# Layer norms of a two-block network taken one token tile at a time

**Profile.** How to read it: one execution, slowest core, us unless ns; L and a number is a source line. 1 busy time by engine, 2 the same in 40 slices (tenths; PEclk the granted TensorE clock), 3 DMA queues, 4 the chain that set the end, 5 groups by cost and what they waited for, 6 DMA issues and landing times.

```text
span 1873.5 us, 29128 instructions
## 1 busy us (share of the span) xinstructions
PE 1640.4 (88%) x11508; PEld 1368.6 (73%) x11508; DVE 735.2 (39%) x1567; ACT 681.0 (36%) x1173; POOL 795.4 (42%) x332
## 2 busy tenths in 40 slices
PE   5987899997987999869988887989799888879896
PEld 5867655447767655439978887988599788879884
DVE  5354311116445111144863345124458533441243
ACT  2433211113442211114356533544343555335442
POOL 2512000005212000016755465878677444658784
PEclk9987899998978999989999898999899998989998
DMA  7214799993207799993533244545444332445450
GB/s 242 86 68 190 307 421 420 420 421 141 106 23 319 314 421 420 422 382 136 174 119 113 91 136 169 193 149 198 157 148 168 113 113 90 164 163 180 158 180 23
DMA packets 55926, 386.87 MB, mean 206 GB/s; under 512 B 6256, under 2 KB 7664, under 8 KB 10480
## 3 DMA queue, kind: packets, MB, share of 16 engines
q1 hardware_dynamic: 55792, 385.01, 54.4%
HBM read 383.94 MB, written 1.05 MB: 205 GB/s over the span
## 4 chain that ended last, share of the span: by engine, by line
PE 65%; DVE 11%; PEld 8%; ACT 5%; issue 4%; DVEq 4%; DMA 2%; POOL 1%; ACTq 1%; PEldq 1%; SPq 0%
PE ps_a L861 10%; PE ps_a L501 7%; PE ps_a L502 7%; PE ps_a L503 7%; PE ps_o L885 6%; PE ps_v L501 5%; PE ps_v L503 4%; PE ps_v L502 4%; PE ps_o L615 3%; PEld ps_v L501 3%; PEld ps_v L503 3%; PEld ps_v L502 2%; DVE ps_o L1853 2%; DMA slabs<-in_w_gate 2%; ACT r L1110 1%
## 5 line engine op out<-in xcount | busy, mean ns | idle before, releaser
L1997 POOL TENSOR_TENSOR w_lo<-slabs,w_hi 128x1024 fp32r<-128x1024 f32 x328 | 795.2, 2432 | 1055.0 <-ACT w_hi L1071 1053.7
L1071 ACT CAST w_hi<-slabs 128x1024 fp32r<-128x1024 f32 x328 | 341.0, 1045 | 374.4 <-PE ps_v L503 262.8
L501 PE MATMUL ps_a<-xT_hi,w_hi 128*128 128x256 f32 (+1 forms) x1360 | 391.9, 288 | 5.9 <-POOL w_lo L1997 5.9
L502 PE MATMUL ps_a<-xT_lo,w_hi 128*128 128x256 f32 (+1 forms) x1360 | 386.6, 284 | 0.0
L503 PE MATMUL ps_a<-xT_hi,w_lo 128*128 128x256 f32 (+1 forms) x1360 | 386.4, 284 | 0.0
L501 PE MATMUL ps_v<-w_hi,xT_hi 128*128 128x256 f32 (+2 forms) x768 | 255.6, 333 | 42.2 <-DVE xT_lo L1418 19.5
L501 PEld LDWEIGHTS ps_a<-xT_hi,w_hi 128*128 128x128 f32 (+1 forms) x1360 | 262.8, 193 | 10.1 <-POOL w_lo L1997 6.7
L502 PEld LDWEIGHTS ps_a<-xT_lo,w_hi 128*128 128x128 f32 (+1 forms) x1360 | 262.5, 193 | 1.5 <-issue 1.4
L503 PEld LDWEIGHTS ps_a<-xT_hi,w_lo 128*128 128x128 f32 (+1 forms) x1360 | 262.2, 193 | 0.0
L502 PE MATMUL ps_v<-w_lo,xT_hi 128*128 128x256 f32 (+2 forms) x768 | 252.7, 329 | 0.0
L503 PE MATMUL ps_v<-w_hi,xT_lo 128*128 128x256 f32 (+2 forms) x768 | 252.5, 329 | 0.0
(11 more groups left out here) (258 smaller groups left out, 2397.1 us busy)
## 6 DMA issues: line engine op xcount, KB each, us to landing
slabs<-in_weights SPq DMA_DIRECT2D x162, 1024.0 KB, 4.9
r<-in_w_gate SPq DMA_DIRECT2D x32, 1024.0 KB, 15.5
r<-in_w_up SPq DMA_DIRECT2D x32, 1024.0 KB, 16.9
slabs<-in_w_up SPq DMA_DIRECT2D x28, 1024.0 KB, 18.4
r<-in_w_down SPq DMA_DIRECT2D x28, 1024.0 KB, 18.4
slabs<-in_w_down SPq DMA_DIRECT2D x24, 1024.0 KB, 18.2
slabs<-in_w_gate SPq DMA_DIRECT2D x20, 1024.0 KB, 18.0
w_places<-in_w_gate SPq DMA_DIRECT2D x8, 1024.0 KB, 14.3
```

The costliest lines, as they stand in the source:

```text
L501: mm(o, w[0], y[0], start=start, stop=False, skip_group_check=True)
L502: mm(o, w[0], y[1], start=False, stop=False, skip_group_check=True)
L1071: nc.scalar.copy(w_hi[:, j % STAGES, 0:n].rearrange("p (k n) -> p k n", n=src.shape[2]), src).then_inc(hi_ready, 1)
L1997: nc.gpsimd.tensor_tensor(lo, src, hi.bitcast(F32), ALU.subtract).then_inc(lo_ready, 1)
```

**Starting point.**

| | us |
|---|---|
| time, median of 3 runs | 1879.26 (1876.64 to 1880.0) |
| the profiled execution's own time | 1875.93 |
| its span in the trace | 1873.5 |
| TensorE matmul busy | 1640.4 (88%) |
| GpSimd busy | 795.4 (42%) |
| VectorE busy | 735.2 (39%) |
| ScalarE busy | 681.0 (36%) |
| TensorE's share of the chain that ended last | 65% |
| VectorE's share of that chain | 11% |

**Computes.**

```python
def layer_norm(x, g, b):
    mu = mean(x, -1); var = mean(square(x - mu), -1)
    return (x - mu) * rsqrt(var + 1e-5) * g + b

for l in range(2):
    u = x @ w_in[l]
    ...                                   # convolution, two attentions, gates: m
    x = layer_norm(ALPHA * x + m @ w_o[l], ln1_g[l], ln1_b[l])
    h = square(relu(x @ w_ff1[l] + b_ff1[l]))
    x = layer_norm(ALPHA * x + h @ w_ff2[l] + b_ff2[l], ln2_g[l], ln2_b[l])
```

**Change tried.** The last slab of w_o is multiplied for the first token tile over all of its depth and then for the second, and so is the last slab of w_ff2. VectorE adds and norms the first tile's part while the second is multiplied, as far as the centring; then comes one inverse root for both tiles, and each tile is scaled and signalled by itself. The transposes of x take the first tile as soon as it is signalled. GpSimd's low part of the first half slab behind a norm waits for both tiles' signals. The inverse root, which every norm of the kernel uses, is one cubic round of four steps and one Newton round of three, behind the first guess. The result is stored by one DMA for each tile.

```diff
...
@@ -469,6 +472,23 @@
                     last.then_inc(v_full, 1)
                     turn_banks.append((nv.n, bank))
                     split_pair[k0 // 2 + b] = n_lo.up()
+
+            def turn_split_x():
+
+                banks = [bank_v() for _ in range(4)]
+                for t in range(TT):
+                    pe.wait_ge(xs_ready, n_xs.up())
+                    for b in range(4):
+                        for kk in range(2):
+                            k = 2 * b + kk
+                            last = nc.tensor.transpose(banks[b][:, kk * SEQ + t * P:kk * SEQ + (t + 1) * P],
+                                                       x[:, t, k * P:(k + 1) * P], ident)
+                        if t == TT - 1:
+                            last.then_inc(v_full, 1)
+                for b in range(4):
+                    turn_banks.append((nv.n - 3 + b, banks[b]))
+                    split_pair[b] = n_lo.up()
+                normed_for[len(slab_halves)] = n_xs.n
 
             split_pair = {}
 
@@ -546,6 +566,19 @@
                     else:
                         last.then_inc(half_read, 1)
                         done(half_read, nread.up())
+
+            def tokens_by_tile():
+
+                split_slab(KD, 256, False)
+                w = [half_weights(KD // 2, 256) for _ in range(2)]
+                for t in range(TT):
+                    bank = bank_v()
+                    for k in range(KD):
+                        last = mm3(bank[:, 0:256], both(xT, ALL, k, slice(t * P, (t + 1) * P)),
+                                   both(w[k // (KD // 2)], ALL, k % (KD // 2), ALL), k == 0, k == KD - 1)
+                    last.then_inc(v_full, 1)
+                done(v_full, nv.n)
+                slab_halves[nhalf.n - 2][2] = (v_full, nv.n)
 
             def output_slabs():
 
...
@@ -1005,9 +1038,10 @@
                     features(v_full, 4, 512, 4 * (i // 2))
                 for i in range(4):
                     split_pair[i] = n_lo.up()
-                for _ in range(4):
+                for _ in range(3):
                     tokens()
-                turn_split(x, KD)
+                tokens_by_tile()
+                turn_split_x()
                 for _ in range(16):
                     features(a_full)
 
@@ -1015,20 +1049,30 @@
                 for i in range(16):
                     split_slab(2, D, False)
                     pe.wait_ge(xT_lo, n_lo.up())
+                    if i == 15:
+                        w = [half_weights(1, D) for _ in range(2)]
+                        for t in range(TT):
+                            for k in range(2):
+                                for n in range(2):
+                                    last = mm3(banks[2 * t + n], both(xT, ALL, 2 * (i % 4) + k, slice(t * P, (t + 1) * P)),
+                                               both(w[k], ALL, 0, slice(n * BANK, (n + 1) * BANK)), False, k == 1)
+                                    if k:
+                                        last.then_inc(v_full, 1)
+                        done(v_full, nv.n)
+                        slab_halves[nhalf.n - 2][2] = (v_full, nv.n)
+                        continue
                     for k in range(2):
                         w = half_weights(1, D)
                         for t in range(TT):
                             for n in range(2):
                                 last = mm3(banks[2 * t + n], both(xT, ALL, 2 * (i % 4) + k, slice(t * P, (t + 1) * P)),
-                                           both(w, ALL, 0, slice(n * BANK, (n + 1) * BANK)), i == 0 and k == 0,
-                                           i == 15 and k == 1)
+                                           both(w, ALL, 0, slice(n * BANK, (n + 1) * BANK)), i == 0 and k == 0, False)
                         if k:
                             last.then_inc(ff_read, 1)
-                            done(ff_read, 16 * l + i + 1)
+                            done(ff_read, 15 * l + i + 1)
                         else:
                             last.then_inc(half_read, 1)
                             done(half_read, nread.up())
-                pe.drain().then_inc(v_full, 4)
 
             pe.wait_ge(const_in, 16)
             pe.wait_ge(vec_rows_in, 16)
...
@@ -1366,13 +1410,20 @@
             def rsqrt(y, v, w):
 
                 v_.tensor_scalar(y.bitcast(I32), v.bitcast(I32), -0.5, 1597463007.0, ALU.mult, ALU.add)
-                for _ in range(3):
-                    ve.drain()
-                    v_.scalar_tensor_tensor(w, y, -0.5, y, ALU.mult, ALU.mult)
-                    ve.drain()
-                    v_.tensor_tensor(w, w, v, ALU.mult)
-                    ve.drain()
-                    v_.scalar_tensor_tensor(y, w, 1.5, y, ALU.add, ALU.mult)
+                ve.drain()
+                v_.scalar_tensor_tensor(w, y, CUBE, y, ALU.mult, ALU.mult)
+                ve.drain()
+                v_.tensor_tensor(w, w, v, ALU.mult)
+                ve.drain()
+                v_.scalar_tensor_tensor(w, w, -1.25 / CUBE, w, ALU.add, ALU.mult)
+                ve.drain()
+                v_.scalar_tensor_tensor(y, w, 1.875, y, ALU.add, ALU.mult)
+                ve.drain()
+                v_.scalar_tensor_tensor(w, y, -0.5, y, ALU.mult, ALU.mult)
+                ve.drain()
+                v_.tensor_tensor(w, w, v, ALU.mult)
+                ve.drain()
+                v_.scalar_tensor_tensor(y, w, 1.5, y, ALU.add, ALU.mult)
                 ve.drain()
 
             def squares(t, i, n, scratch):
...
@@ -1802,20 +1852,24 @@
             def bn_part(t, i, n):
                 v_.bn_stats(bn[:, t, i, :], x[:, t, i * n:(i + 1) * n])
 
-            def layer_norm(g, b, parts):
-                for t in range(TT):
-                    v_.bn_aggr(mv[:, t, :], bn[:, t, 0:parts, :])
-                ve.drain()
+            def centred(t, g, parts):
+
+                v_.bn_aggr(mv[:, t, :], bn[:, t, 0:parts, :])
+                ve.drain()
+                if t == 0:
+                    v_.scalar_tensor_tensor(x[:, t, :], x[:, t, :], mv[:, t, 0:1], rows[:, g, :], ALU.subtract, ALU.mult)
+
+            def scaled_rows(g, b, ready):
                 v_.tensor_scalar(ssq[:, 0:TT], mv[:, :, 1], EPS2, None, ALU.add)
                 ve.drain()
                 rsqrt(rstd[:, 0:TT], ssq[:, 0:TT], nt_a[:, 0:TT])
                 for t in range(TT):
-                    v_.scalar_tensor_tensor(x[:, t, :], x[:, t, :], mv[:, t, 0:1], rows[:, g, :], ALU.subtract, ALU.mult)
-                ve.drain()
-                for t in range(TT):
-                    last = v_.scalar_tensor_tensor(x[:, t, :], x[:, t, :], rstd[:, t:t + 1], rows[:, b, :], ALU.mult,
-                                                   ALU.add)
-                return last
+                    if t:
+                        v_.scalar_tensor_tensor(x[:, t, :], x[:, t, :], mv[:, t, 0:1], rows[:, g, :], ALU.subtract,
+                                                ALU.mult)
+                        ve.drain()
+                    v_.scalar_tensor_tensor(x[:, t, :], x[:, t, :], rstd[:, t:t + 1], rows[:, b, :], ALU.mult,
+                                            ALU.add).then_inc(ready, 1)
 
             def mixer2(l):
                 lam_init = 0.8 - 0.6 * math.exp(-0.3 * l)
@@ -1947,7 +2001,14 @@
                     split_lo(mT[:, 2 * i:2 * i + 2, :], 2 * i, 2)
                 add_to_x(ALPHA, lambda t, n: bn_part(t, n, 256))
                 ve.wait_ge(rows_in, 16 + 80 * (l + 1))
-                layer_norm(0, 1, 4).then_inc(xs_ready, 1)
+                for t in range(TT):
+                    y = x[:, t, 768:1024]
+                    v_.scalar_tensor_tensor(y, y, ALPHA, bank_v()[:, 0:256], ALU.mult, ALU.add).then_inc(v_free, 1)
+                    ve.drain()
+                    bn_part(t, 3, 256)
+                    ve.drain()
+                    centred(t, 0, 4)
+                scaled_rows(0, 1, xs_ready)
                 turned_lo(KD, lambda k: None)
                 for s in range(16):
                     ve.wait_ge(relu_ready, 16 * l + s + 1)
@@ -1965,9 +2026,9 @@
                         v_.tensor_tensor(xv, xv, bank_v(), ALU.add).then_inc(v_free, 1)
                         ve.drain()
                         bn_part(t, n, BANK)
-                ve.drain()
-                layer_norm(3, 4, 2)
-                ve.drain()
+                    ve.drain()
+                    centred(t, 3, 2)
+                scaled_rows(3, 4, xs_ready if l < DEPTH - 1 else x_final)
 
             ve.sem_inc(v_free, 4)
             ve.sem_inc(o_free, 2)
@@ -1978,19 +2039,18 @@
             rms_scale(2)
             ve.wait_ge(rows_in, 16)
             for t in range(TT):
-                last = v_.scalar_tensor_tensor(x[:, t, :], x[:, t, :], rstd[:, t:t + 1], rows[:, 0, :],
-                                               ALU.mult, ALU.mult)
-            last.then_inc(xs_ready, 1)
```

(21 more changed lines are left out.)

**Estimate beforehand.** The prediction took the layer norms, where TensorE idles while VectorE works alone, and the final store as the path setting the end. Savings of 7.6, 3.1, 3.2, 2.4 and 0.7 sum to 17.0: 1879.3 less 17 is about 1862 us, range 1855 to 1870.

**After the run.** The edit saved 0.74% of the run time.

The kernel after takes 1863.22 us (median, 1861.07 to 1865.17), beside 1877.18 us for the kernel before: a ratio of 0.9926, with a 95% interval of 0.9914 to 0.9938. That is 14.0 us, or 0.74%, faster, where 17 us and 1862 us were forecast. The profiled execution took 1863.23 us, with a span of 1860.5 us (before: 1873.5).

A forecast was written before the change was run, and what follows sets the result against it.

The forecast's parts named there:

- One row pass vanishes behind the multiplication: At a first norm, one of four row passes at 1.24 us leaves the wait, hidden behind the multiplication.
- its 4.5 us at a first norm: Estimated saving at each first norm from hidden row pass, shorter root and earlier transposes, before the last slab's wait; net 3.8.
- the root has 0.5: At a first norm, the inverse root was to lose two steps of 0.24 us.
- half of the transposes: At a first norm, only half of the transposes' 3.67 us was to come behind the last signal.
- its price of 0.8: At the last slab's start, an estimated wait of 0.8 us because both halves' low parts are needed.
- the 29 us: Loss if TensorE waited behind four norms for three GpSimd halves at 2.43 us: about 1891 us; not expected, slower 0.03.
- 3.8, 3.1 and 3.8 us ahead of a multiplication: Net savings forecast: 3.8 us at each of two first norms, 3.1 us at the second norm between the layers.
- At the end 3.2 us: Saving forecast at the kernel's end, where only half of the store is left.
- forecast 10.4 and 14: At second norms, the norm was to end 10.4 us after TensorE instead of 14.
- 0.7 us by its transposes: Saving of 0.7 us forecast at the norm between the blocks.
- The RMS norms' 2.4 us: The shorter root in the five RMS norms was to give 5 x 0.47 = 2.4 us.

**Why the prediction was right, and where it was wrong.**

A stretch around a layer norm is here the time from the end of the last weight slab but one to the first multiplication behind the norm. A layer's first norm stands behind the multiplication by w_o, its second behind w_ff2.

**The size and the sign.** 1862 us was forecast, 1863.22 was measured, 14.0 us less than before (ratio 0.9926, interval 0.9914 to 0.9938). That the time came within 1.2 us is partly luck: the forecast took 17.0 us off a start of 1879.3 us, the median of three runs, while the start that belongs to the measured time is 1877.18 us, of six. A gain of 17.0 us would be a ratio of 0.9910, just outside the interval. And two of the reasons given for the gain were wrong.

**The main cause.** By the time, the gain has two parts of about equal size that nearly add. One is that GpSimd keeps still during the norms: the kernel before with this wait alone took 0.9964 of its time, 5.9 us less. The other is the norm taken tile by tile, with its transposes, the shorter root and the divided store: without the wait, and with the old order of the multiplications, that took 0.9967, 6.1 us less. Together, still with the old order, they took 0.9928, and the whole change 0.9926. In the stretches the second part is the larger: the wait alone shortens those around the norms by 4.7 us, the second part alone by 7.7 us, and the store by 1.5. The time of that kernel fell by less; in its trace other stretches are longer, such as the second layer's mixer in the second block with 289.5 us instead of 286.3.

**"One row pass vanishes behind the multiplication": the step that failed.** The prediction took the first tile's sum, statistics and centring out of the wait by multiplying the last slab one tile after the other. Of its 4.5 us at a first norm the root has 0.5 and half of the transposes 1.8, which leaves 2.2 us for this step, or 1.4 after its price of 0.8. With the order of the multiplications alone undone, so that the centring pass stands behind TensorE's end again, the kernel took 1863.82 us, and the stretch around a first norm 16.81 and 17.16 us instead of 16.68 and 16.78: the step is worth 0.1 and 0.4 us. VectorE does get ahead by 1.2 us, but TensorE pays it before the norm: it waits 0.82 us, because the new order needs both halves' low parts at the slab's start, and the slab takes 0.2 us longer. That price was forecast (0.8 us); that it would nearly cancel the benefit was not seen. With the order undone each tile still has its own signal, by which VectorE begins 1.3 us ahead of TensorE's end; what this part of the overlap is worth, no run shows.

**GpSimd's wait, forecast as a risk, is about half of the gain by the time.** The prediction only asked what TensorE would lose when three low parts are no longer prepared: 0.46 to 0.47 us behind each of three layer norms, as it turned out, not the 29 us that were named as the strongest way to a slower kernel. It didn't ask what VectorE gets back. Beside GpSimd, VectorE's sums of squares took 1.88 to 2.01 us instead of 0.69, a pass over a row 3.41 instead of 1.28, and a step on two numbers per partition 2.22 instead of 0.17. The row was there to see: at the first norm of the kernel before one small step took 1.48 us, until GpSimd's subtraction ended, and the next one 0.17:

```profile
1141.66 2.34 POOL L1997 TENSOR_TENSOR w_lo<-slabs,w_hi 128x1024 fp32r<-128x1024 f32 x1 [0.48 <-ACT w_hi L1071]
1142.55 1.48 DVE L1809 TENSOR_SCALAR small<-small 128x2 f32<-128x2 f32 x1
1144.11 0.17 DVE L1368 TENSOR_SCALAR small<-small 128x2 int32<-128x2 int32 x1
```

With the new order and no wait this becomes worse, as both halves of the last slab are freed at once: that kernel took 1873.99 us, a ratio of only 0.9986, with 20.7 us at a first norm where even the kernel before has 20.2. With neither the new order nor the wait a first norm took 18.1 us.

What slows beside GpSimd here has its operands in SBUF. The subtraction of the low part of x, with one operand in PSUM, took 0.41 to 0.43 us in the 32 places of the kernel after where GpSimd runs beside it, as in all 40 places of the kernel before, where GpSimd rests. The Trainium skill, in "SBUF — State Buffer", section "Who interferes with whom", states that a VectorE instruction with two SBUF inputs contends with a GpSimd instruction that reads SBUF, and that one in a mode that uses two ports shares a pair of ports with GpSimd, which whoever issues first gets for the whole instruction. The trace agrees: the stalled steps, at 2.19 and 2.22 us, end within 0.1 us of GpSimd's subtractions.

**The norms, in numbers.** Forecast were 3.8, 3.1 and 3.8 us ahead of a multiplication; 3.53, 3.13 and 3.42 came. At the end 3.2 us was forecast and 2.2 came from the norm and 1.4 from the store. Part of a first norm's 3.5 us is GpSimd's (1.3 us, by the kernel before with the wait alone), which the sum did not have. 1.0 us is the transposes' (measured by starting them together; 1.8 forecast), 0.4 to 0.8 us the root's (0.5 forecast); the order gives 0.1 to 0.4 us (1.4 forecast). If these add, 0.3 to 0.4 us are left over that no run separates. So the size at a first norm was nearly met because a term that was left out made up for two that were too large, and that is luck. At the last norm VectorE's chain was forecast well: it ended 10.3 us after TensorE instead of 13.8 (forecast 10.4 and 14). But with the order undone it ended 11.6 us after TensorE, whose last slab then took 1.3 us less, and the stretch came out the same, 17.04 and 17.00 us.

**The norm between the blocks** was to give 0.7 us by its transposes. From TensorE's last multiplication to its next it gave 2.7 us (17.40 to 14.70): 2.1 us came with GpSimd's wait alone, and 0.7 us goes again when the transposes are started together. It began its scaling 2.2 us sooner after the first addition, as GpSimd no longer lengthens the sums of squares. The root gives nothing there, as with the old root it takes 14.69 us: VectorE waits for the DMA of the gain in either case, 1.55 us before and 3.66 us after. The DMA is issued 3.04 us earlier (834.12 instead of 837.16), as soon as VectorE has done its sums, but takes 5.8 us to land instead of 4.1.

**The RMS norms' 2.4 us were not seen in the time.** They are there in TensorE's waits, as 2.0 us. Behind the first RMS norm the first multiplication starts at 23.67 us instead of 24.14, and the waits at the three next ones are 3.99, 10.34 and 4.30 us instead of 4.49, 11.21 and 4.48; with the old root put back all four are as before. The first block's last additions to x nevertheless began 0.78 us later than before (828.20 and 827.42), and with the old root the time was 1863.41 us, a difference from the change that can't be measured. TensorE's clock covers it: over 87.0 us of the second layer's attention it was granted at 1.00, at full speed all the way, in the kernel before, and at 0.94 over the 92.2 us that the kernel before with GpSimd's wait alone took for the same instructions. The Trainium skill, in "TensorE: Matmul & The Clock Gate", section "What's actually happening", states that the number of matmuls that run slow before the clock rises varies from run to run of one kernel. The two traces, 5.2 us apart, are in keeping with it. In the second layer's mixer of the second block the clock took 3.1 us back (0.93 granted instead of 0.95). Whether the change's new timing leads there, or chance, one trace of each kernel doesn't tell.

**What to carry to other kernels.**

Before you rearrange a serial chain of VectorE, look for steps in it that last several times their usual time, and for what GpSimd does in that moment: here a wait of two lines that holds GpSimd back gave about as much time (5.9 us) as the whole rewriting of the norm without it (6.1 us). Where a rearrangement frees several buffers at once, ask which engine will rush to fill them, and what it will collide with. An overlap is worth only what it saves beyond its own entry price: the new order saved 1.2 us behind the last slab and paid 1.05 us at its start and in it.

**What the runs showed of the hardware.**

- A VectorE step on 128x2 values can take 2.2 us instead of 0.17 beside one GpSimd subtraction of 128x1024 (2.3 us), and a pass over a row 3.41 instead of 1.28. The additions from PSUM to x kept their 0.68 us beside it, and the subtractions from PSUM their 0.41 to 0.43 us.
- A chain of dependent small VectorE steps, each behind a drain, costs 0.24 us a step, of which 0.16 to 0.17 us is the step itself.
- The same instructions took 87.0 and 92.2 us in two kernels that differ only later on, with TensorE's granted clock at 1.00 and 0.94. From 484 to 494 us it was 1.00 in one and 0.83 in the other, which is a third of the stretch at the lower of its two levels, 1.2 GHz ((1 - 0.83) / 0.5). A gain of 2 us in a 90 us stretch can't be read from one trace of each kernel.
- A DMA of one gain row to all partitions (512 KB) took 4.1 us to land when issued at 837.16 in the kernel before, and 5.8 us when issued 3 us earlier, while weights were still arriving.
